# Which partitions of an expert's slot block hold tokens: in order, or in steps of four

## The chip, the cores and the metric

The kernel runs on one core of one Trainium2 chip. The metric is device time in microseconds, the median of three runs, less is better. The core has five compute engines, each with its own instruction stream: TensorE (PE, matmul), VectorE (DVE), ScalarE (ACT), GpSimd (POOL) and SyncE (SP, here only an issuer of transfers). Sixteen DMA engines move data between HBM and the on-chip memory SBUF, which has 128 partitions. "DMA engine" below always means one of these sixteen.

## The reference

Two layers, each a gated token mixer and then a mixture of experts, over 528 tokens (16 learned ones and 512 inputs) of width 1024. The change touches the mixture alone:

```python
pg = softmax(hf @ wg_r + bg_r);  pg_top, g_sel = top_k(pg, 1)           # one group of 4
le = (hf @ we_r + be_r).reshape(N, 4, 8)                                 # 8 experts a group
pe_top, e_sel = top_k(softmax(le[chosen group]), 2)                      # two of its experts
w_e = pe_top / sum(pe_top) * pg_top
for each of the 32 experts:                                              # each a SwiGLU of width 256
    y += c_e * (silu(h @ gate_e) * (h @ up_e)) @ down_e                  # c_e is 0 for tokens not sent there
```

Each token goes to two experts, so a layer sends 2 x 528 = 1056 rows to 32 experts, 33 each on average. The router, worked out on the reference's inputs, gives the experts 0 to 31 these numbers of tokens:

```
first layer   29 28 28 33 39 36 27 28 25 40 32 41 27 29 32 34 45 37 38 33 27 28 23 43 28 33 39 25 38 37 39 35
second layer  34 30 30 28 31 31 31 25 32 48 34 39 33 36 54 38 30 35 34 27 37 36 28 31 26 34 32 30 29 34 33 26
```

## The kernel before

The mixer of a layer ends with normalised token rows in the DRAM tensor `xrow` (528 rows of 4 KB). VectorE then turns the router's logits into two index tables, and the experts follow one after another.

**Slots.** Each expert has a block of 64 slots, and slot p stands in partition p of the gathered tile. A token that an expert takes has a rank there, 0, 1, 2 and so on; `r_` holds it. VectorE compares a constant row `io64` of 64 numbers with each token's rank (L1598 for the gather's table, L1622 for the scatter's): the slot whose number equals the rank gets the token. With `io64` = 0, 1, ..., 63, rank r stands in partition r. The tables `idx` (64 partitions, a column for each expert) and `sct` (128 partitions) then hold a row number for each filled slot, and a number out of bounds for each empty one, which the transfer skips.

**Gather and scatter.** GpSimd issues both, in this form:

```python
pool.indirect_dma_start(xg[0:SLOTS, e % 2, :], None, xrow, IndirectOffsetOnAxis(ap=idx[:, e:e + 1], axis=0), bounds_check=LT - 1, ...)
pool.indirect_dma_start(yrow, IndirectOffsetOnAxis(ap=sct[:, e:e + 1], axis=0), ysb[:, e % 2, :], None, bounds_check=4 * LT - 1, ...)
```

The gather (L2165) brings one 4 KB row to each filled one of 64 partitions. The scatter (L2172) writes an expert's result: 128 partitions of 2 KB, the left half of slot p's row in partition p and the right half in partition 64 + p. Gather e waits until TensorE has transposed the rows of expert e - 2 (two buffers); scatter e - 4 follows it in GpSimd's stream.

**An expert on TensorE.** `gate_up` (L1039, 32 matmuls from the gate and up weights), the transposes of the next expert's rows (L1028), the previous expert's `down` (L1060), and two transposes (L1049). These take all 64 slots, filled or not.

**Weights.** SyncE loads each expert's gate and up weights (L555, 1 MB each, 8 KB for each partition) and its down weights (L561, two loads of 512 KB, 4 KB for each partition) into a ring of six buffers. A buffer is loaded again as soon as `gate_up` (or `down`) of its expert is over. An expert therefore moves 3 MB of weights, 33 x 4 KB gathered and 33 x 4 KB scattered on average.

Of the kernel before, what the change touches and what calls it, by code (L numbers as in the profile page):

```python
# [30 lines left out]
P = 128  # L31
# [17 lines left out]
SLOTS = 64  # L49
XBLK = (2 * LT) // SLOTS  # L50
NBLK = NE + XBLK
# [177 lines left out]
def shape_constants():  # L229

    def rope(hd):
        rot = hd // 4
        inv = np.float32(500000.0) ** (-np.arange(0, rot, 2, dtype=np.float32) / np.float32(rot))
        ang = np.arange(LT, dtype=np.float32)[:, None] * inv[None, :]
        out = np.zeros((P, 2, NT, rot // 2), np.float32)
        for i in range(NT):
            out[:TS[i], 0, i] = np.cos(ang[T0[i]:T0[i] + TS[i]])
            out[:TS[i], 1, i] = np.sin(ang[T0[i]:T0[i] + TS[i]])
        return out.reshape(P, -1)

    s, t = np.arange(P)[:, None], np.arange(P)[None, :]
    lv = np.zeros((P, INNER, BLK), np.float32)
    sb_, tb_ = s % BLK, t[:, 0:BLK]
    lv[:, 0] = sb_ == tb_
    for l in range(1, INNER):
        half = 2 ** (l - 1)
        lv[:, l] = (sb_ // (2 * half) == tb_ // (2 * half)) & (sb_ % (2 * half) < half) & (tb_ % (2 * half) >= half)
    cols = [
        np.eye(P), np.ones((P, P)), (s < t),
        rope(AD), rope(ID),  # L250
        np.broadcast_to(np.arange(64.0), (P, 64)), np.broadcast_to(np.arange(NBLK, dtype=float), (P, NBLK)),
        np.broadcast_to(np.arange(NE, dtype=float), (P, NE)),
        np.broadcast_to(np.arange(NG, 0, -1.0), (P, NG)), np.broadcast_to(np.arange(EPG, 0, -1.0), (P, EPG)),
        np.broadcast_to(SLOTS * np.arange(1.0, KMAX + 1), (P, KMAX)),
        1 + np.arange(P)[:, None] + np.tile(T0, 2)[None, :] + np.repeat([0, LT], NT)[None, :],
        np.arange(P)[:, None] // SLOTS - 2,
        np.broadcast_to(~np.isin(np.arange(LT), T0), (P, LT)),
    ]
    sizes = [c.shape[1] for c in cols]
    return np.concatenate([np.asarray(c, np.float32) for c in cols], 1), sizes, lv.reshape(P, -1)  # L260


def program(nc, a, out):
    _, sizes, _ = shape_constants()
    with ExitStack() as ctx:
        start = {}
# [1975 lines left out]
```

## Time and profile before

| | us |
|---|---|
| median of 3 runs | 1740.31 (1739.37 to 1741.62) |
| profiled execution, its own time | 1751.9 |
| its span, first to last instruction | 1750.3 |

The profiled execution is 11.6 us (0.7%) longer than the median; differences in the trace are carried over to the median as they are. The experts of the first layer stand between about 610 and 870 us of the span, those of the second between about 1467 and 1724 us.

### The profile page before, as it was taken

Reading aid. Unit: us, or ns where it says so; the run is one execution under the profiler, and the core shown is the slowest. Engines: PE = TensorE matmul, PEld = TensorE weight load, DVE = VectorE, ACT = ScalarE, POOL = GpSimd, SP = SyncE. Lnnn points to the kernel's source line nnn. Section 1 sums busy time; section 2 is a strip of 40 time slices with the busy share of each in tenths; the row PEclk is TensorE's granted clock in tenths of the full one; section 3 lists DMA queues with packets and bytes.
Section 4 is the critical chain, followed back from the end, with each engine's and each line's share of the span. In section 5 each row is a group of like instructions: output and inputs, shape, how many; then the busy total and the mean of one; then the engine's idle time right before and its main releaser. Section 6 shows DMA issues by size and latency. Waiting matters only on the chain.

```text
span 1750.3 us, 30305 instructions
## 1 busy us (share of the span) xinstructions
PE 1489.7 (85%) x11834; PEld 1157.7 (66%) x11834; DVE 713.2 (41%) x1718; ACT 589.2 (34%) x1051; POOL 343.4 (20%) x235
## 2 busy tenths in 40 slices
PE   3999976989999599988569999689899986998782
PEld 3878976976776455555358799689678664555451
DVE  5136988044362411111152299851454324111114
ACT  5234454355422011111143355444554120111112
POOL 4201240220300022222132023313003001222210
PEclk8988996989999599999879899789899977999996
DMA  6111240111253799999642023202114377999994
GB/s 228 49 49 49 97 147 9 68 61 67 83 195 120 298 350 387 387 394 391 242 173 96 5 94 121 75 22 102 44 43 139 134 275 264 388 378 396 396 370 170
DMA packets 91990, 321.95 MB, mean 184 GB/s; under 512 B 15376, under 2 KB 15760, under 8 KB 75232
## 3 DMA queue, kind: packets, MB, share of 16 engines
q1 hardware_dynamic: 75376, 289.46, 43.9%
q0 software_dynamic: 10240, 17.33, 3.0%
q10 hardware_dynamic: 6256, 13.51, 2.1%
q8 instruction: 82, 1.34, 0.3%
q14 instruction: 36, 0.29, 0.0%
HBM read 302.49 MB, written 34.01 MB: 192 GB/s over the span
## 4 chain that ended last, share of the span: by engine, by line
PE 54%; SPq 17%; DVE 15%; issue 6%; DMA 4%; ACT 3%; POOL 0%; ACTq 0%; DVEq 0%; POOLq 0%
PE ps L737 15%; PE ps L760 12%; SPq L555 10%; SPq L561 6%; PE ps L1039 5%; PE ps L747 3%; PE ps L980 3%; DMA r<-w_expert_up 2%; PE ps L1060 2%; DVE sc L1373 2%; PE ps L960 2%; PE ps L988 1%; PE ps L728 1%; PE ps L902 1%; PE ps L803 1%
## 5 line engine op out<-in xcount | busy, mean ns | idle before, releaser
L760 PE MATMUL ps<-x_high,chunk_high_a 128*128 128x264 f32 x896 | 266.5, 297 | 8.4 <-POOL gate_up_low L2114 6.3
L760 PE MATMUL ps<-x_high,gate_up_low 128*128 128x264 f32 x896 | 262.6, 293 | 0.0
L760 PE MATMUL ps<-x_low,chunk_high_a 128*128 128x264 f32 x896 | 262.5, 293 | 0.0
L2114 POOL TENSOR_TENSOR gate_up_low<-gu_ring,chunk_high_a 128x1024 fp32r<-128x1024 f32 x56 | 135.7, 2436 | 468.4 <-ACT chunk_high_a L1753 468.4
L760 PEld LDWEIGHTS ps<-x_high,chunk_high_a 128*128 128x128 f32 x896 | 177.3, 198 | 13.8 <-issue 13.3
L760 PEld LDWEIGHTS ps<-x_low,chunk_high_a 128*128 128x128 f32 x896 | 177.4, 198 | 0.0
L760 PEld LDWEIGHTS ps<-x_high,gate_up_low 128*128 128x128 f32 x896 | 177.1, 198 | 0.0
L1659 DVE COPY r<-ps 128x512 f32<-128x512 f32 x64 | 44.2, 691 | 302.6 <-PE ps L1028 302.6
L2165 POOL DMA_INDIRECT r<-xrow,idx x64 | 61.3, 957 | 493.7 <-PE ps L1028 260.4
L737 PE MATMUL ps<-gate_up_low,x_high 128*128 128x512 f32 (+1 forms) x352 | 144.7, 411 | 0.0
L2040 ACT ACTIVATE r<-ps 128x256 f32<-128x256 f32 x64 | 24.5, 383 | 313.7 <-PE ps L1039 313.7
L2172 POOL DMA_INDIRECT yrow<-r,sct x64 | 64.6, 1009 | 149.5 <-ACT r L2051 147.5
L2051 ACT ACTIVATE r<-ps 128x512 f32<-128x512 f32 x64 | 38.2, 597 | 160.9 <-PE ps L1060 160.9
L1039 PE MATMUL ps<-gu_ring,r 128*64 128x256 f32 x640 | 78.5, 401 | 14.6 <-DMA gu_ring<-w_expert_up 13.3
L737 PE MATMUL ps<-chunk_high_a,x_high 128*128 128x512 f32 (+1 forms) x208 | 87.6, 421 | 2.3 <-issue 2.3
L1753 ACT ACTIVATE chunk_high_a<-gu_ring 128x1024 fp32r<-128x1024 f32 x80 | 83.2, 1051 | 8.1 <-PE ps L774 3.5
L1028 PEld LDWEIGHTS ps<-tables,r 64*128 64x128 f32 x512 | 61.2, 200 | 26.6 <-issue 26.6
L2114 POOL TENSOR_TENSOR gate_up_low<-gu_ring,chunk_high_b 128x1024 fp32r<-128x1024 f32 x16 | 37.8, 2384 | 208.2 <-ACT chunk_high_b L1753 208.2
L737 PEld LDWEIGHTS ps<-gate_up_low,x_high 128*128 128x128 f32 (+1 forms) x352 | 66.2, 188 | 18.5 <-issue 1.7
L1485 DVE CUSTOM_DVE_ANT_0 pr<-ps,sc 16x16 f32<-16x16 f32 (+4 forms) x80 | 34.8, 434 | 106.3 <-PE ps L902 106.0
L1665 DVE TENSOR_TENSOR r<-ps,r 128x128 f32<-128x128 f32 x64 | 18.6, 291 | 141.7 <-ACT r L2045 141.7
L1039 PEld LDWEIGHTS ps<-gu_ring,r 128*64 128x64 f32 x640 | 51.3, 144 | 36.7 <-issue 19.4
(337 smaller groups left out, 3025.4 us busy)
## 6 DMA issues: line engine op xcount, KB each, us to landing
gu_ring<-w_in SPq DMA_DIRECT2D x20, 2048.0 KB, 9.2
r<-w_expert_down SPq DMA_DIRECT2D x44, 512.0 KB, 19.2
gu_ring<-w_expert_gate SPq DMA_DIRECT2D x20, 1024.0 KB, 19.2
gu_ring<-w_expert_up SPq DMA_DIRECT2D x20, 1024.0 KB, 24.1
dn_ring<-w_expert_down SPq DMA_DIRECT2D x40, 512.0 KB, 19.0
expert<-w_expert_gate SPq DMA_DIRECT2D x12, 1024.0 KB, 17.5
expert<-w_expert_up SPq DMA_DIRECT2D x12, 1024.0 KB, 23.4
expert<-w_expert_down SPq DMA_DIRECT2D x24, 512.0 KB, 19.1
```

What stands on the lines that cost most here:

```text
L555: sp.dma_start(wgu[b][:, m, :, :], a[name][bass.ds((L * NE + e) * D, D), :].rearrange("(p c) f -> p c f", p=P)).then_inc(sem[f"wg{b}"], 16)
L561: sp.dma_start(wdn[b][j], a["w_expert_down"][bass.ds((L * NE + e) * FF + j * P, P), :]).then_inc(sem[f"wd{b}"], 16)
L737: last = mm(s[0:TS[i], 0:n], x[:, c, T0[i]:T0[i] + TS[i]], w[:, c, :], start=c == 0 and k == 0, stop=c == KC - 1 and k == 2)
L747: last = mm(o[:, lo:hi], lhs(c), rhs(c, lo, hi), start=c == 0, stop=c == nk - 1)
L760: last = mm(o[:, lo:hi], w[:, c, quarter(name, j)], x[:, c, lo:hi], start=c == 0 and k == 0, stop=c == KC - 1 and k == 2)
L980: last = mm(o[:, lo:hi], w[:, j, c * P:(c + 1) * P], y[:, j, lo:hi], start=j == 0 and k == 0, stop=j == 3 and k == 2)
L1028: last = tr(slab(0)[:, u * 512 + c * SLOTS:u * 512 + (c + 1) * SLOTS], xg[0:SLOTS, u, c:D:KC], ident[0:SLOTS, 0:SLOTS])
L1039: last = mm(slab(1)[m * SLOTS:(m + 1) * SLOTS, u * 512:u * 512 + FF], xT[:, u, c, :], wgu[b][:, m, c, :], start=c == 0, stop=c == KC - 1, ...
L1753: A(high[:, :, cols], w[:, :, cols], ACT.Copy).then_inc(sem["part_high"], 1)
L2114: G.tensor_tensor(low[:, :, cols], w[:, :, cols], high[:, :, cols].bitcast(F32), ALU.subtract).then_inc(sem["low_p"], 1)
L2165: pool.indirect_dma_start(xg[0:SLOTS, e % 2, :], None, xrow, bass.IndirectOffsetOnAxis(ap=idx[:, e:e + 1], axis=0), bounds_check=LT - 1, o ...
L2172: pool.indirect_dma_start(yrow, bass.IndirectOffsetOnAxis(ap=sct[:, e:e + 1], axis=0), ysb[:, e % 2, :], None, bounds_check=4 * LT - 1, oo ...
```

## The change

One constant table changes: the 64 numbers of `io64`. Slot p now asks for rank (p mod 4) x 16 + p // 4, so that ranks 0 to 15 stand in partitions 0, 4, 8, ..., 60, ranks 16 to 31 in partitions 1, 5, ..., 61, ranks 32 to 47 in 2, 6, ..., 62 and the rest in 3, 7, ..., 63. Gather and scatter both follow, since both tables are made from `io64`. Each engine executes the same instructions in the same order as before.

```diff
     cols = [
         np.eye(P), np.ones((P, P)), (s < t),
         rope(AD), rope(ID),
-        np.broadcast_to(np.arange(64.0), (P, 64)), np.broadcast_to(np.arange(NBLK, dtype=float), (P, NBLK)),
+        np.broadcast_to((np.arange(SLOTS) % 4) * 16.0 + np.arange(SLOTS) // 4, (P, SLOTS)), np.broadcast_to(np.arange(NBLK, dtype=float), (P, NBLK)),
```

## Rows read from the trace of the kernel before

**Rows 1.** The page: span, TensorE's busy time, the slices' DMA, the DMA queues.

```profile
span 1750.3 us, 30305 instructions
...
PE 1489.7 (85%) x11834; PEld 1157.7 (66%) x11834; DVE 713.2 (41%) x1718; ACT 589.2 (34%) x1051; POOL 343.4 (20%) x235
...
DMA  6111240111253799999642023202114377999994
...
q1 hardware_dynamic: 75376, 289.46, 43.9%
q0 software_dynamic: 10240, 17.33, 3.0%
```

**Rows 2.** Windows of the first layer's experts; the last three columns: clock, DMA share, GB/s.

```profile
640.00:660.00 20.00, 20.00 (x148) 11.18 (x146) 2.95 (x6) 3.44 (x9) 5.43 (x6) 1.00 1.02 393
720.00:740.00 20.00, 19.66 (x147) 11.76 (x148) 2.95 (x6) 3.23 (x9) 5.29 (x6) 1.00 1.02 387
760.00:780.00 20.00, 16.58 (x110) 10.33 (x112) 1.97 (x4) 2.30 (x6) 3.93 (x4) 0.91 1.02 396
800.00:820.00 20.00, 17.61 (x116) 10.60 (x112) 1.96 (x4) 2.30 (x6) 3.93 (x4) 0.89 1.02 397
```

**Rows 3.** The chain that ended last: start us, us, what; both layers' experts.

```profile
676.25 5.19 SPq L555
...
831.01 22.06 DMA r<-w_expert_up
853.32 6.53 PE ps L1039 x32
...
1686.66 21.32 DMA r<-w_expert_up
1708.33 5.36 PE ps L1039 x32
```

**Rows 4.** TensorE's waits, 600 to 875 us: total us, times, longest.

```profile
PE ps L1039 <- DMA r<-w_expert_up: 8.1, 3, 3.8
```

**Rows 5.** The gathers, all 64: the issue's ns, and the transfer's landing.

```profile
L2165 POOL DMA_INDIRECT r<-xrow,idx x64: 934/954/1124, 597.5 to 1687.7; - x64
...
DMA to landing us min/median/max: 3.0/7.0/8.4
```

**Rows 6.** Windows over the second gather of the first layer, with no other transfer running.

```profile
600.55:600.80 0.25, 0.00 (x0) 0.00 (x0) 0.25 (x1) 0.00 (x0) 0.00 (x0) 0.50 1.01 230
600.80:601.20 0.40, 0.00 (x0) 0.00 (x0) 0.37 (x4) 0.00 (x0) 0.00 (x0) 0.50 0.40 144
```

**Rows 7.** A window over the start of expert 30's scatter, first layer, no other transfer running.

```profile
864.67:864.84 0.17, 0.17 (x2) 0.00 (x0) 0.00 (x0) 0.00 (x0) 0.00 (x0) 1.00 0.98 386
```

**Rows 8.** Windows of the end of the second layer's experts.

```profile
1694.00:1696.00 2.00, 2.00 (x10) 0.61 (x10) 0.69 (x1) 0.00 (x0) 0.00 (x0) 1.00 1.02 410
...
1698.00:1700.00 2.00, 2.00 (x20) 1.61 (x22) 0.00 (x0) 0.00 (x0) 0.54 (x1) 1.00 0.96 400
1700.00:1702.00 2.00, 2.00 (x20) 1.40 (x17) 0.00 (x0) 0.27 (x1) 0.00 (x0) 1.00 0.91 372
1702.00:1704.00 2.00, 2.00 (x14) 0.99 (x13) 0.69 (x1) 0.12 (x1) 0.00 (x0) 1.00 0.76 301
1704.00:1706.00 2.00, 0.88 (x6) 0.20 (x2) 0.29 (x1) 0.77 (x2) 0.00 (x0) 1.00 0.28 115
1706.00:1708.00 2.00, 0.00 (x0) 0.00 (x0) 0.00 (x0) 0.00 (x0) 0.98 (x1) 1.00 0.21 84
1708.00:1710.00 2.00, 1.67 (x12) 1.32 (x14) 0.00 (x0) 0.00 (x0) 0.00 (x0) 0.76 0.08 29
1710.00:1712.00 2.00, 2.00 (x13) 1.35 (x12) 0.00 (x0) 0.00 (x0) 0.00 (x0) 0.50 0.02 6
```

**Rows 9.** Timeline: the gather of expert 9, and the transposes that read its rows.

```profile
656.84 0.95 POOL L2165 DMA_INDIRECT r<-xrow,idx  x1 [3.23 <-PE ps L1028]
...
668.63 1.09 PE L1028 MATMUL ps<-tables,r 64*128 64x64 f32 x8
```

## The prediction

> **What bounds the kernel now.** I read the page first. TensorE is busy for 85% of the span, but the slices' DMA row holds two stretches of nines, one in each layer [rows 1], and those are the experts. The whole change lies there: it alters no instruction, only which partitions of a gather and a scatter are filled. So I read the experts by windows next [rows 2]. From 640 us on the sixteen DMA engines stand at a share of 1.02 in each window, that is, all of them work all the time. TensorE is busy for 20.00 of 20 us at first, on weights loaded ahead, but for 16.58 and 17.61 later. The chain of waits says the same [rows 3]: from 676 us it runs through SyncE's weight loads, and it leaves the layer's experts through the last up-weights, issued at 831.01 and landed 22.06 us later, on which the last `gate_up` starts at 853.32. The second layer ends alike, at 1708.33. TensorE waits for such loads up to 3.8 us at a time [rows 4]. The reader should keep: a stage of experts ends when the last DMA engine has moved its share of the last up-weights.
>
> That it is one late engine, and not all sixteen together, shows in the windows of the second layer's end [rows 8]. No loads are left behind the last ones there, and the share falls from 1.02 through 0.76 and 0.28 to 0.08 while the last loads land: engine after engine is done, and TensorE stands still from 1705 to 1708.33 for the last few. Against a share of 1.02 the windows from 1698 to 1710 lose 0.12 + 0.22 + 0.52 + 1.48 + 1.62 + 1.88 = 5.8 us of every engine's time, and the 0.02 of the last window is 0.6 us of one engine, so with those 0.6 us the busiest engine is about 6.4 us behind the mean one. Weights are cut evenly, so gather and scatter must make that lead.
>
> **What decides who moves which row.** Two places show it with nothing else running. The second gather of the first layer is for an expert with 28 tokens [rows 6]. 230 GB/s over 0.25 us is 57.5 KB, 14 rows of 4096 bytes; 144 GB/s over 0.40 us is 57.6 KB, 14 rows again. So 14 engines start a row each, and the same number of rows follows once these are through. With rank r in partition r, partitions 0 to 27 are filled; 14 engines of 16 with two rows each means that an engine takes two neighbouring partitions of the lower 32, and the two engines of 28 to 31 have none. Engines with four neighbours each would have been seven, with four rounds. 64 partitions over 16 engines are four each, so an engine has two more in the upper 32. I take them as the same pair, 32 higher: engine j has 2j, 2j+1, 2j+32 and 2j+33. The scatter is 128 partitions, eight for each engine. Its window starts with 386 GB/s over 0.17 us, 65.6 KB, that is 16 packets of 4 KB in which two neighbours' halves go together [rows 7], so all 16 engines have filled partitions there with 39 tokens. I take groups of four neighbours and the four 32 higher.
>
> The Trainium skill's page "DMA: Bandwidth & Descriptors" (section "The descriptor swizzle") gives such groups, four neighbours and the four 32 above, for a transfer of 128 partitions; nothing in it is about 64. The scatter's window agrees with it, as it would with other splits.
>
> **The change part by part.** *Table and engines' streams:* a constant has other values; no instruction is added or moved, so DVE, POOL, SP and PE cost the same. *Bytes:* the same rows are moved. *Gather:* in the new table engine j's four partitions hold, for even j, ranks of the first two sixteens (p mod 4 is 0 or 1), and for odd j, ranks from 32 on. Nearly all experts have 25 tokens or more, so the even engines get four rows of almost every expert, the odd ones a row now and then. Before, each had two, and the lowest up to four. I count the busiest engine, j = 0. Before: two rows for each of 32 experts, one more if there are 33 tokens (17 experts of the first layer, 15 of the second) and one if there are 34 (14 and 13): 95 and 92 rows. After, it has ranks 0, 16, 8 and 24, so four rows whenever there are 25 tokens: 127 and 128. *Scatter:* in rows of 4 KB (two halves), engine 0 had 92 and 85.5, since partitions 0 to 3 are always filled and 32 to 35 were first among the upper ones. Steps of four give each group two filled partitions out of four first, so it falls to 73.5 and 73. *Both:* 95 + 92 = 187 becomes 200.5, and 177.5 becomes 201. Before, that engine was alone ahead of a mean of 132; now eight engines stand between 174 and 201 and eight below 91.
>
> *Price of a row.* The gather and scatter queue spends 3.0% of 16 x 1750.3 us for 17.33 MB [rows 1], 0.199 us for 4096 bytes, its empty slots included. The weight queue spends 43.9% for 289.46 MB, 0.174 us. A third value comes from the end of the second layer: 6.4 us behind the mean for 177.5 - 132 = 45.5 rows, 0.141 us. I take 0.174, the middle one, and keep 0.141 and 0.199.
>
> *Sum.* The busiest engine gains 13.5 + 23.5 = 37 rows. Those of the first three gathers of a layer fall before the loads saturate the engines, so 29 of 32 count: 37 x 0.91 x 0.174 = 5.9 us, between 4.7 and 6.7. All of it is on the path [rows 3], since the last up-weights land that much later and nothing hides that. I round to 6.0 us: the profiled execution would take 1751.9 + 6.0 = 1757.9, and the median, 11.6 us below it, 1746.3.
>
> *What is covered.* A gather lands later, as an even engine has two more rows to fit between weight packets: 2 x (0.199 + 0.35 for an 8 KB packet at the weight queue's price) = 1.1 us on a landing of at most 8.4 [rows 5]. The gather of expert 9 is issued at 656.84 and read at 668.63, 11.8 us later [rows 9], so 2.3 us are still to spare; without that cover, 1.1 us for each expert would be added. Nothing on GpSimd waits for the landing. The last expert's down-weights stand behind the up-weights and shift with them.
>
> **The rivals.**
> *Same time.* If the sixteen engines share one limit, the eight light engines' early end speeds up the eight heavy ones. For it: 393 GB/s at a share of 1.02, but 410 in a window without gathers [rows 2, 8], so there is something common. If the heavy ones gain that 4% over the last 17 us of a layer (their lead of some 100 rows), that gives back 0.7 us a layer; it would have to be several times as much to bring the sum under 3.5 us. Time: 1740 to 1743.
> *Faster, by easier gathers.* If the common loss of 410 - 393 GB/s, 4% of some 235 us or 9.7 us a layer, comes from sixteen engines that fetch rows at once, eight fetching might halve it: 2 x 4.9 = 9.7 us back against 6.0 lost, 1736.6. It decides from 6.0 us, about 30% of that loss. Against it: the number of rows is the same, and each then stays longer on the queues.
> *Faster, since gathers go by fours.* If the rows of the gather's window were misread and an engine took four neighbours, engine 0 would now have 128 gathered rows a layer, and steps of four would give it 81 and 80. With the scatter's numbers that is 220 to 154.5 and 213.5 to 153, 126 rows less, x 0.91 x 0.174 = 20 us: 1720. By the cited page's groups, carried over to 64 partitions, it would be this case. Two rounds of 14 rows speak against it.
> *Faster a little, since the upper pair belongs to another engine.* If the pair 32 higher went to the neighbour (engine j and the upper pair of j + 1, or j - 1 for odd j), each engine would have two of the first 32 ranks in both layouts. The busiest would go from 181 to 150.5 rows and from 164.5 to 151.5, 43.5 rows less, x 0.91 x 0.174 = 6.9 us: 1733.4. Against it: two engines would then be last together (164.5 and 163 rows in the second layer), and the last full window shows 0.02 x 16 x 2 us = 0.6 us of one engine's work [rows 8], which fits one late engine better than it fits two.
> *Slower by more.* If the scatter goes by pairs too, even engines carry all of it as well: about 128 + 125 rows against 187 and 178, some 141 rows, 22 us, 1762. The window of the scatter doesn't exclude it.
>
> **How the numbers follow.** Forecast (1743.8 to 1749): 0.52. Same time: 0.21. Easier gathers 0.10, by fours 0.04, other upper pair 0.05. Slower by more (from 1749 on): 0.08. I count what differs from 1740.3 by under 0.2%, 3.5 us, as no change, about what this measurement can tell. Slower: 0.52 + 0.08 = 0.60; same 0.21; faster 0.19. The range takes in the bounds of the row's price and the middle of the cases next to it, 1737 to 1753.
>
> **What would show it.** Right: at the end of each layer's experts the DMA share falls to about a half early and stays there, since eight engines are left, where before it fell engine by engine; the last `gate_up` of the first layer starts about 2 us later against the layer's start, that of the second about 4 us; a gather alone shows 8 rows in a round and four rounds; landing grows by about 1 us, and TensorE still waits for no gather. Wrong: an even fall of the share at the end, two rounds of 14 rows as before, or a higher GB/s in the windows from 640 on with an earlier last `gate_up`.

## The result, and the profile after

The changed kernel takes 1751.79 us, median of 9 runs (1747.82 to 1762.81), against 1740.31 of before; over nine runs of each the ratio is 1.0065, with a 95% interval of 1.0047 to 1.0083, so 8 to 14 us slower. The forecast was 1746.3: the sign was right, the size about half.

The spans of the two profiled executions are nearly equal, 1750.0 us here and 1750.3 before. That hides the change. In the profile of before the first `gate_up` of the first layer started at 609.28 us, here at 603.14, before any slot is in use; a second trace with ranks in order (`order_turn0`, below) has it at 603.90. After the last `gate_up` of the second layer 39.7 us are left here, 42.0 before and 40.1 in `order_turn0`, so that part varies without the change too. So I compare the expert stages alone, each from its first `gate_up` to the start of its last one.

The page of the changed kernel: span, TensorE's busy time, the slices' DMA, and the queues of the weights (q1) and of gather and scatter (q0).

```profile
span 1750.0 us, 30305 instructions
...
PE 1488.8 (85%) x11834; PEld 1159.6 (66%) x11834; DVE 714.9 (41%) x1718; ACT 589.4 (34%) x1051; POOL 342.6 (20%) x235
...
DMA  6111240111344699999732023202114376999994
...
q1 hardware_dynamic: 75376, 289.46, 44.2%
q0 software_dynamic: 10240, 17.33, 3.0%
```

Beside [rows 1] one number has moved: the same 289.46 MB of weights, in as many packets, held the engines for 44.2% of the span in place of 43.9%. That is 0.3% of 1750, about 5 us (3 to 7, as the shares are rounded) for each of 16 engines. The queue of gather and scatter itself kept its 3.0%.

The chain that ended last, and from the timeline the last `gate_up` of the first layer (the chain leaves that layer by another way):

```profile
603.14 5.98 PE ps L1039 x32
...
831.63 13.84 SPq L548
845.58 4.04 SPq L561
849.67 9.19 DMA r<-w_expert_down
858.95 1.95 PE ps L1060 x8
...
1463.20 6.03 PE ps L1039 x32
...
1688.59 21.50 DMA r<-w_expert_up
1710.33 3.67 PE ps L1039 x32
```

```profile
850.32 1.55 PE L1039 MATMUL ps<-r 128*64 128x256 f32 x6 [2.02 <-DMA r<-w_expert_up]
```

The stages take 850.32 - 603.14 = 247.2 us and 1710.33 - 1463.20 = 247.1 us. Before they took 853.32 - 609.28 = 244.0, and 241.8 from 1466.53 to 1708.33. So the first is 3.2 us longer, the second 5.3, and both still wait for up-weights at their end. In the first layer the chain now ends with the last down-weights, whose issue begins at 845.58, some 17 us after that of the last up-weights; TensorE waits 1.3 us for them.

Windows of the end of the second layer's experts, to be read beside [rows 8]:

```profile
1694.00:1696.00 2.00, 2.00 (x20) 1.46 (x17) 0.00 (x0) 0.38 (x1) 0.00 (x0) 1.00 1.04 338
1696.00:1698.00 2.00, 2.00 (x10) 0.55 (x9) 0.69 (x1) 0.07 (x1) 0.00 (x0) 1.00 1.01 400
1698.00:1700.00 2.00, 0.18 (x2) 0.00 (x0) 0.29 (x1) 0.70 (x2) 0.59 (x1) 1.00 0.65 266
1700.00:1702.00 2.00, 1.95 (x10) 1.44 (x12) 0.00 (x0) 0.00 (x0) 0.40 (x1) 0.53 0.62 243
...
1706.00:1708.00 2.00, 2.00 (x12) 0.78 (x11) 0.69 (x1) 0.00 (x0) 0.00 (x0) 1.00 0.48 203
1708.00:1710.00 2.00, 0.67 (x4) 0.20 (x2) 0.29 (x1) 0.77 (x2) 0.10 (x1) 1.00 0.45 186
1710.00:1712.00 2.00, 1.67 (x16) 1.39 (x18) 0.00 (x0) 0.00 (x0) 0.87 (x1) 1.00 0.48 191
1712.00:1714.00 2.00, 2.00 (x22) 1.59 (x20) 0.00 (x0) 0.00 (x0) 0.00 (x0) 1.00 0.03 10
```

The reader is to see the shape. Before, the share fell engine by engine, from 1.02 to 0.08 over 10 us. Now half of the engines are done within some two us and the other half works on alone, at a share near 0.5, for 12 us.

But there is a second thing, which the ends don't show. Windows of the stretches in which all engines work, first of the kernel before, then of the changed one (last three columns as in [rows 2]):

```profile
644.00:829.00 185.00, 170.61 (x1196) 99.98 (x1196) 22.98 (x48) 27.56 (x72) 46.31 (x48) 0.96 1.02 390
1502.00:1684.00 182.00, 163.36 (x1172) 96.29 (x1170) 22.87 (x47) 26.44 (x70) 46.25 (x47) 0.98 1.02 388
```

```profile
644.00:829.00 185.00, 167.03 (x1158) 98.19 (x1154) 22.74 (x47) 27.12 (x71) 46.20 (x47) 0.96 1.02 383
1502.00:1684.00 182.00, 163.85 (x1134) 96.53 (x1132) 22.64 (x46) 26.45 (x69) 45.23 (x46) 0.96 1.02 384
```

At the same full share, sixteen busy engines bring 383 and 384 GB/s in place of 390 and 388. A stage of some 237 us then takes 237 x 7/383 = 4.3 us longer in the first layer and 237 x 4/384 = 2.5 us in the second. For the end I add up, over the last 24 us before the last `gate_up` in windows of 2 us, what the share lacks of 1.02: 5.0 and 4.3 us before, 5.2 and 6.3 now, so 0.2 and 2.0 more. Together 6.8 + 2.2 = 9.0 us, against 3.2 + 5.3 = 8.5 in the stages and 11.3 (8 to 14) by the ratio of the medians. By this count about three quarters of the loss is slower traffic while all engines work, and a quarter the late engines that I had forecast.

The split is rough. By layers the count gives 4.3 + 0.2 = 4.5 us where the stage shows 3.2, and 2.5 + 2.0 = 4.5 where it shows 5.3. It rests on one trace of each kernel, 1 GB/s is 0.6 us of a layer, and for the layouts below the same count misses a stage by up to 3.4 us. In the first layer the end also shows too little: loads of the next stage reach the free engines 4 to 5 us before the last `gate_up`, and the share is full again.

```profile
844.00:846.00 2.00, 2.00 (x19) 1.46 (x15) 0.00 (x0) 0.38 (x1) 0.00 (x0) 1.00 0.51 206
846.00:848.00 2.00, 2.00 (x10) 0.62 (x10) 0.69 (x1) 0.00 (x0) 0.00 (x0) 1.00 0.92 291
```

### The profile page after: what moved, and what is told of

It is laid out like the page before. It is cut to its first block, busy times and chain, and to the rows that moved or that the text cites. A ratio compares the mean times of both kernels' runs of the same rounds, so it can differ in the third digit from the quotient of the medians.

```text
span 1750.0 us, 30305 instructions
## 1 busy us (share of the span) xinstructions
PE 1488.8 (85%) x11834; PEld 1159.6 (66%) x11834; DVE 714.9 (41%) x1718; ACT 589.4 (34%) x1051; POOL 342.6 (20%) x235
## 3 DMA queue, kind: packets, MB, share of 16 engines
q1 hardware_dynamic: 75376, 289.46, 44.2%
## 4 chain that ended last, share of the span: by engine, by line
PE 52%; SPq 19%; DVE 15%; issue 7%; DMA 3%; ACT 3%; POOL 0%; ACTq 0%; DVEq 0%; POOLq 0%
PE ps L737 15%; PE ps L760 12%; SPq L555 11%; SPq L561 7%; PE ps L1039 4%; PE ps L980 3%; PE ps L747 3%; DVE sc L1373 2%; PE ps L1060 2%; PE ps L960 2%; PE ps L728 1%; PE ps L988 1%; DMA r<-w_expert_up 1%; PE ps L902 1%; PE ps L803 1%
```

## The experiments

Twelve kernels, each timed in five rounds beside the kernel before on the same chip (its medians there: 1743.94, 1743.57 and 1745.18 us for the three groups of four). "Less" and "more" in us are worked out from the ratio to it. Layouts are changed in the table `io64`, or by a turn of an expert's ranks, which is added to the ranks on VectorE before the comparison (it holds while no expert has over 64 tokens, as here):

```diff
+        np.broadcast_to(10.0 * np.arange(NE) % SLOTS, (P, NE)),            # turn, one number for each expert
...
+                link(tt(turned, s_[:, 0:NT * NE].rearrange("p (i n) -> p i n", n=NE), bc(turn, 1, NT), ALU.add))
...
-                    last = tt(tmpC[:, c], CC[:, c], s_[:, 0:NT * NE].rearrange("p (i n) -> p i n", n=NE), ALU.mult)
+                    last = tt(tmpC[:, c], CC[:, c], turned, ALU.mult)
...
+                link(ts(e_, r_, float(SLOTS), -float(SLOTS), ALU.is_ge, ALU.mult))
+                link(tt(r_, r_, e_, ALU.add))
```

Theory 1 is the prediction's: the stage ends with the busiest engine, and each of its rows more or less costs 0.91 x 0.174 = 0.158 us. Theory 2, the rival: only the spread of a single gather counts, and eight engines with four rows each slow all the others.

All layouts in one table. "Rows" are those of the busiest engine by the counting of the prediction, first and second layer; "GB/s" those of the windows 644 to 829 and 1502 to 1684 us; "idle" what the share lacks of 1.02 at the end, as above (windows over 1.02 count as none); "stage" from the first `gate_up` to the start of the last.

| layout | rows | GB/s | idle, us | stage, us | ratio to before, 95% |
|---|---|---|---|---|---|
| in order (before) | 187, 177.5 | 390, 388 | 5.0, 4.3 | 244.0, 241.8 | 1 |
| steps of four (the change) | 200.5, 201 | 383, 384 | 5.2, 6.3 | 247.2, 247.1 | 1.0065 (1.0047 to 1.0083) |
| `two` | 160.5, 159 | 388, 390 | 0.9, 1.3 | 239.5, 239.1 | 0.9963 (0.9939 to 0.9987) |
| `byengine` | 256, 256 | 370, 371 | 8.5, 10.1 | 260.5, 260.2 | 1.0209 (1.0174 to 1.0244) |
| `four_alt` | 149.5, 146 | 383, 383 | 0.2, 0.6 | 241.2, 240.3 | 1.0002 (0.9981 to 1.0024) |
| `order_turn0` | 187, 177.5 | 390, 389 | 4.8, 4.3 | 244.2, 241.5 | 0.9988 (0.9968 to 1.0009) |
| `order_turn10` | 135, 136 | 380, 381 | 0.3, 0.3 | 242.1, 240.8 | 0.9999 (0.9979 to 1.002) |
| `two_turn10` | 135, 135 | 385, 382 | 0.2, 0.4 | 240.5, 239.5 | 0.9988 (0.9966 to 1.001) |
| `order_half10` | 135, 136 | 385, 386 | 0.3, 0.2 | 240.2, 237.9 | 0.9965 (0.9943 to 0.9988) |
| `two_half10` | 135, 135 | 387, 386 | 0.4, 0.4 | 240.0, 237.7 | 0.9969 (0.9947 to 0.999) |
| `order_odd32` | 187, 177.5 | 387, 388 | 4.3, 4.3 | 244.2, 241.9 | 0.9994 (0.9976 to 1.0011) |
| `order_odd16` | 159, 154 | 384, 385 | 1.1, 1.7 | 241.7, 239.9 | 0.9982 (0.9964 to 1.0) |

A second reading of the traces goes the same way as the GB/s. The time that the weights' packets held each engine, the share of q1 times the span, is 768 or 769 us in order, in `order_turn0` and in `two`, 774 in steps of four, 775 in `four_alt` and `order_turn10`, and 786 in `byengine`, each to within 1 us; the bytes and packets are the same in all. Smaller differences it doesn't follow: `order_odd16`, with 384 and 385 GB/s, has 768 as well.

**Steps of two (`two`).**

```diff
+        np.broadcast_to((np.arange(SLOTS) % 2) * 32.0 + np.arange(SLOTS) // 2, (P, SLOTS)), ...
```

> Ranks in steps of two: slot p holds rank (p mod 2) x 32 + p // 2, so each DMA engine has one of the first 16 ranks and one of the next 16, and then one more. No instruction differs from the kernel before. The busiest engine has 160.5 and 159 rows of gather and scatter in the two layers, before it has 187 and 177.5, with steps of four 200.5 and 201. Theory 1 (the busiest engine sets the end; 0.174 us a row, 29 of 32 experts count): 45 rows less, 7 us faster than before, about 1733. Theory 2 (what costs is that a gather is fetched by eight engines in place of fourteen to sixteen): as before, within 2 us.

Measured: 1736.55 us, 6.4 us less, faster than either kernel. Theory 1 as it stood: at 0.158 us the 26.5 and 18.5 rows fewer are 4.2 and 2.9 us, and the ends lack 4.1 and 3.0 us less. Windows of the end of its second layer:

```profile
1687.00:1689.00 2.00, 2.00 (x13) 0.83 (x12) 0.69 (x1) 0.00 (x0) 0.00 (x0) 1.00 0.97 394
1689.00:1691.00 2.00, 0.72 (x4) 0.20 (x2) 0.29 (x1) 0.77 (x2) 0.05 (x1) 1.00 0.84 348
1691.00:1693.00 2.00, 0.00 (x0) 0.00 (x0) 0.00 (x0) 0.00 (x0) 0.94 (x1) 1.00 0.68 274
```

The share is still at 0.68 just before the last `gate_up` starts at 1693.12, where in order it had been at 0.21 [rows 8]: all engines end nearly together.

**All early ranks on engines 0 to 7 (`byengine`).** Rank is p mod 32 // 2 x 4 + p // 32 x 2 + p mod 2, so the first 32 ranks stand in partitions 0 to 15 and 32 to 47.

> Ranks fill engine after engine: the first four ranks stand in the four partitions of engine 0, the next four in those of engine 1. A gather of 33 rows lies on eight or nine engines, as with steps of four, but they are the same low engines that also carry the scatter: the busiest has 256 rows in each layer, 147.5 more than before together. Theory 1: 23 us slower than before, 1763, and 12 us slower than steps of four. Theory 2: as steps of four, about 1752.

Measured: 1778.17 us, 36.4 more, beyond either theory. That it is about their sum (23 and 11) is chance, since the parts are others: the ends lack 3.5 + 5.8 = 9.3 us more, and 370 and 371 GB/s in place of 390 and 388 cost 237 x 20/370 + 237 x 17/371 = 23.7 us. Windows of its saturated stretches and of its end:

```profile
644.00:829.00 185.00, 158.55 (x1092) 93.35 (x1088) 21.36 (x43) 24.72 (x65) 43.27 (x44) 0.95 1.01 370
1502.00:1684.00 182.00, 156.02 (x1095) 91.85 (x1093) 21.66 (x44) 25.30 (x66) 43.27 (x44) 0.97 1.01 371
...
1719.00:1721.00 2.00, 0.49 (x6) 0.44 (x8) 0.00 (x0) 0.00 (x0) 0.99 (x1) 1.00 0.40 161
1725.00:1727.00 2.00, 2.00 (x19) 1.48 (x16) 0.07 (x1) 0.39 (x1) 0.00 (x0) 1.00 0.26 109
```

Both effects are there: a tail with a quarter of the engines, and 370 GB/s while all of them work.

**Steps of four, odd experts turned by 32 (`four_alt`).** The heavy engines change from expert to expert, but a single gather keeps its eight engines with four rows.

> Steps of four, but the ranks of odd experts are turned by 32, so that the even engines gather for one expert and the odd engines for the next: each gather still lies on eight engines, four rows each, but the busiest engine has 149.5 and 146 rows in the two layers, 69 fewer than before. Three small VectorE instructions are added to the router of each layer, about 1 us each layer. Theory 1: 11 us faster than before less 2 us for the instructions, about 1731. Theory 2: as steps of four plus 2 us, about 1754. In between if both hold.

Measured: 1745.0 us against 1743.94, between the theories. Its tail is gone (0.2 and 0.6 us idle), but it keeps the 383 GB/s of steps of four. Here theory 1 alone falls, and so does theory 2 alone.

**The added instructions alone (`order_turn0`).** A turn of 0 for each expert.

> The control for the turned kernel: ranks in order as before, with the three added VectorE instructions and a turn of 0 for every expert. Both theories: 1 to 3 us slower than before.

Measured: 1742.69 us, no difference. The three instructions cost nothing that shows, and the stages repeat those of before within 0.3 us.

**The turn by 10 e (`order_turn10`, `two_turn10`).** The diff above, in order and with steps of two.

> Ranks in order as before, but expert e's ranks are turned by 10 e modulo 64 (the three added VectorE instructions were seen to cost nothing). A single gather is as before, up to 14 or 16 engines with two to four rows each; over all experts the busiest engine has 135 and 136 rows in place of 187 and 177.5, hardly more than the mean of 132. Theory 1 (a stage of experts ends with the busiest DMA engine, 0.158 us for a row) expects 93.5 x 0.158 = 14.8 us less than the kernel before. Theory 2 (what counts is only how many rows of one gather stand on an engine) expects no change, since that stays as it was.

> Steps of two (all 16 engines take two rows of the first 32 ranks and a third beyond) with the same turn by 10 e modulo 64. The busiest engine has 135 rows in both layers, and no engine has over three rows of a gather with up to 48 tokens. Theory 1 expects 94.5 x 0.158 = 14.9 us less than the kernel before, the same as for the turn alone. Theory 2 expects what steps of two alone gave, 6 us less. If both hold together, 15 us less for the balance and a few more for gathers that are spread a little better.

Measured: 1744.3 and 1742.76 us, no change in either; both expectations of theory 1 (15 us) fall. Windows of `order_turn10`, saturated and at its end:

```profile
644.00:829.00 185.00, 168.88 (x1202) 99.36 (x1200) 23.59 (x48) 27.56 (x72) 47.22 (x48) 0.98 1.02 380
1502.00:1684.00 182.00, 167.63 (x1188) 98.65 (x1184) 22.91 (x47) 27.09 (x72) 46.25 (x47) 0.97 1.02 381
...
1703.00:1705.00 2.00, 1.00 (x6) 0.20 (x2) 0.29 (x1) 0.77 (x2) 0.00 (x0) 1.00 1.03 428
1705.00:1707.00 2.00, 0.00 (x0) 0.00 (x0) 0.00 (x0) 0.00 (x0) 0.98 (x1) 0.77 0.98 395
```

The end is nearly even, 0.98 until the last `gate_up` at 1707.44, and by the idle column that does save 4 to 5 us a layer. The engines brought 380 GB/s all the way there, though, which costs 237 x 10/380 = 6.2 us in the first layer and 237 x 7/381 = 4.4 in the second. A single gather has the same count of rows on the engines as in order, so theory 2 did not foresee this either.

**Without gathered rows (`nog_order`, `nog_four`).** The gather's table is out of bounds in every slot; the experts work on zeros, the scatter still writes.

```diff
-                link(ts(vt[0:SLOTS, 1, 0:NE], v_, 0.5, FAR, ALU.is_lt, ALU.mult))
+                link(ts(vt[0:SLOTS, 1, 0:NE], v_, FAR, FAR, ALU.is_lt, ALU.mult))
```

> As before (ranks in order), but the gather's table is out of bounds in every slot: no row is fetched, the experts work on zeros, and the output is not the reference's. The scatter still writes its rows. What gathers cost in all: by their rows on the busiest engine, (95 + 92) x 0.158 = 30 us less than before, if TensorE does not take over as the bound first; with the slowing of the weight packets around each gather on top, up to 50 us less.

> The same without gathered rows, but with the slots in steps of four. Only the scatter is left to feel the layout: its busiest engine has 73.5 and 73 rows against 92 and 85.5 in order. Theory 1 (the gather pays for steps of four) expects the same time as without gathers in order, or up to 31 x 0.158 = 5 us less. If the scatter (or something else that follows the table) were what steps of four cost, it would be about 11 us slower than the same without gathers in order.

Measured: 1693.97 us (ratio 0.9712, 0.9685 to 0.974) and 1687.97 us (0.9686, 0.966 to 0.9713). So the gathers cost 50 us, and steps of four are not slower without them. Windows of `nog_order` and then of `nog_four`, second layer, and the chain of `nog_order` there:

```profile
1500.00:1640.00 140.00, 140.00 (x1027) 78.72 (x1023) 19.69 (x40) 23.12 (x61) 40.35 (x41) 1.00 1.02 416
1500.00:1630.00 130.00, 130.00 (x948) 72.76 (x948) 18.71 (x38) 21.57 (x57) 37.37 (x38) 1.00 1.02 416
```

```profile
1512.59 3.60 PE ps L1039 x32
1519.46 3.60 PE ps L1039 x32
```

416 GB/s at a full share: without rows to fetch the same engines move 7% more, scatters included. TensorE is busy for 140 of 140 us and starts a `gate_up` every 6.87 us, and waits for loads only at the stage's end, 3.0 us in the first layer. So it holds the stage now, and the 27 us that the first stage loses (244.0 to 217.1) may be less than what a layer's gathers cost the loads. It could also hide a slower scatter in the time of `nog_four`. The loads don't show one, though: 416 GB/s in both kernels, and an end that lacks 0.1 and 0.5 us in steps of four against 0.7 and 1.5 in order. What steps of four cost lies in the gather, not in the scatter.

**The turn inside each half (`order_half10`, `two_half10`).** Ranks are turned by 10 e modulo 32, and ranks under 32 stay under 32; seven VectorE instructions more.

```diff
+                link(ts(turned, rk_, 32.0, 32.0, ALU.is_ge, ALU.mult))
+                link(tt(turned, turned, rk_, ALU.add))
+                link(tt(turned, turned, bc(turn, 1, NT), ALU.add))
...
+                link(ts(e_, r_, 32.0, -32.0, ALU.is_ge, ALU.mult))
+                link(ts(o_, r_, 96.0, -32.0, ALU.is_ge, ALU.mult))
```

Two new theories stand here for the loss of GB/s under a turn; both are in the expectations.

> In order, but expert e's ranks are turned by 10 e modulo 32 inside each half: ranks 0 to 31 stay in partitions 0 to 31, the rest in 32 to 63 (seven VectorE instructions more in a layer). The busiest engine has 135 and 136 rows, as with the turn modulo 64, but a gather's first 32 ranks no longer stand partly below and partly above partition 32. Theory A (the turn modulo 64 won the end of the stage and lost the same in GB/s while all engines work, since its gathers write both halves at a time) expects 390 GB/s in the saturated windows as in order, a full DMA share until the last up-weights, and 2 x 4.3 = 8.6 us less than before. Theory B (engines that are even with each other slow each other) expects 381 to 383 GB/s as with the turn modulo 64, and no change.

> Steps of two with the same turn by 10 e modulo 32 inside each set of 32 ranks; busiest engine 135 rows in both layers. Theory A expects the 388.5 GB/s of steps of two and no late engine at the end: 7 to 8 us less than before, a little better than steps of two alone. Theory B expects 383 GB/s, and about 1 us less than before.

Measured: 1738.93 and 1737.57 us, 6.1 and 5.4 less, both faster than either kernel and not to be told from `two`. Windows of `order_half10`:

```profile
644.00:829.00 185.00, 171.00 (x1204) 99.67 (x1202) 23.88 (x49) 28.33 (x74) 47.56 (x50) 0.97 1.02 385
1502.00:1684.00 182.00, 164.30 (x1175) 96.22 (x1170) 23.30 (x47) 27.53 (x72) 45.24 (x46) 0.99 1.02 386
...
1693.00:1695.00 2.00, 0.00 (x0) 0.00 (x0) 0.00 (x0) 0.00 (x0) 0.98 (x1) 1.00 0.99 401
```

The end is even, and GB/s stands between the two theories: of what the turn modulo 64 lost about half comes back.

**Odd experts turned by 32 or 16, in order (`order_odd32`, `order_odd16`).**

> In order, with the odd experts' ranks turned by 32: their first 32 ranks stand in partitions 32 to 63, on the same engines as before, so the busiest engine keeps 187 and 177.5 rows. Neither half is mixed within the first 32 ranks. Theories A and B both expect no change (390 GB/s). If what costs is a row above partition 32 as such, GB/s falls by about half of the 9 that the turn modulo 64 lost, and the time grows by some 5 us.

> In order, with the odd experts' ranks turned by 16: their first 32 ranks stand in partitions 16 to 47, so eight engines write the lower and eight the upper half at the same time. The busiest engine has 159 and 154 rows, as with steps of two. Theory A expects GB/s to fall by half of what the turn modulo 64 lost, to about 385, which costs 2.8 us a layer, against 3.5 won at its end: 1 to 2 us less than before. Theory B expects 388 to 390 GB/s and the 6 us of steps of two.

Measured: 1741.84 us (no change) and 1739.28 us (3.1 less, its interval reaching to none). By GB/s, 387 and 388 for the first are within 3 of in order, so a row above partition 32 costs little in itself; 384 and 385 for the second are what theory A expects. But `order_half10` with 385 and 386 mixes no halves within the first 32 ranks. So neither A nor B covers all four.

## Why the prediction was right, and where it was off

**Direction and place: right; the time by luck in part.** The experts' stages are longer, their ends show eight engines left over, and without gathers steps of four cost nothing. But 1751.79 us lies above the forecast's own 1743.8 to 1749, in the part of the range that I had kept for "slower by more", whose cause, a scatter by pairs, is not there.

**The term of the busiest engine: right in kind, too large.** I forecast 13.5 x 0.158 = 2.1 us for the first layer and 3.7 for the second; the ends show 0.2 and 2.0 more. In the second layer that is 2.0/23.5 = 0.085 us a row, where from steps of two to order it is 3.0/18.5 = 0.16; in the first the next loads hide a part. My first rival, a limit that all engines share, doesn't explain it. The eight engines that are left, over the 12 us of the tail:

```profile
1698.00:1710.00 12.00, 8.80 (x52) 5.24 (x50) 1.27 (x3) 1.85 (x5) 1.10 (x2) 0.86 0.55 223
```

At a share of 1.02 that would be 223 x 1.02/0.55 = 414 GB/s, no more than the 416 of sixteen engines without gathers. So the light engines' early end doesn't show as a gain of the heavy ones, and why a row costs less here stays open.

**The step that failed: "Bytes: the same rows are moved",** and with it the sum. It held the packets' price fixed and counted only whose they are. The price itself depends on where rows stand: 390 and 388 GB/s became 383 and 384, 6.8 us over both layers, more than the 5.9 that I had for the busiest engine. I had seen the quantity, as 410 against 393 GB/s in windows without and with gathers, and made it the rival "easier gathers", 9.7 us back. What gathers cost the weights does change with the layout, but the sign was wrong: in steps of four they slow the weights more than in order. That the number of engines does it is not shown, as the turn by 10 e leaves each gather as many rows on as many engines as in order, and brought 380.

**The other rivals.** "By fours" (1720) and "the upper pair belongs to another engine" (1733.4) fall with the sign. "The scatter goes by pairs" (1762) falls with the kernels without gathers, where steps of four are not slower than order and end more evenly.

**What would show it.** Half the share early: yes. The last `gate_up` 2 and 4 us later: 3.2 and 5.3, though mostly by the slower traffic. A gather alone in four rounds of eight: the count of engines agrees, clean rounds don't show. Windows over the second gather of the first layer, which fetches 28 rows:

```profile
594.48:594.70 0.22, 0.00 (x0) 0.00 (x0) 0.22 (x1) 0.00 (x0) 0.00 (x0) 0.50 0.67 112
594.70:595.20 0.50, 0.00 (x0) 0.00 (x0) 0.43 (x4) 0.00 (x0) 0.00 (x0) 0.50 0.25 82
595.20:595.40 0.20, 0.00 (x0) 0.00 (x0) 0.17 (x1) 0.00 (x0) 0.00 (x0) 0.50 0.41 164
595.40:595.85 0.45, 0.00 (x0) 0.00 (x0) 0.41 (x2) 0.00 (x0) 0.00 (x0) 0.50 0.10 36
```

112 x 0.22 + 82 x 0.50 + 164 x 0.20 + 36 x 0.45 = 115 KB, the 28 rows in 1.37 us, 22 of them at shares under a half; in order all 28 took 0.65 us [rows 6]. Landing 1.1 us later: only 0.2 to 0.3, from the view of the gather's line, to be read beside [rows 5]:

```profile
DMA to landing us min/median/max: 3.2/7.3/8.7
```

TensorE waits for no gather, as forecast.

## What to carry over

Where a transfer with a row for each partition runs beside saturated weight loads, two things follow from the layout: which engine is last at the end, and how much all engines bring while they work. The first can be counted beforehand; the second has to be measured, and a layout that evens out the first can lose as much by the second, as the turn by 10 e did. Here a plain stride of two, all sixteen engines with two rows of each gather, won the end without losing GB/s, with no instruction added.

## What the runs showed of the hardware

**Gathers cost far more than their bytes.** A layer's 1056 rows are 4.3 MB, 10.4 us at 416 GB/s; without them the first stage is 27 us shorter, and TensorE holds it then. The page of `nog_order` shows where the time was, to be read beside [rows 1]:

```profile
span 1695.1 us, 30305 instructions
...
q1 hardware_dynamic: 75376, 289.46, 43.9%
q0 software_dynamic: 10240, 8.69, 1.5%
```

Over both layers the queue of gather and scatter held each engine 27 us less (3.0% of 1750.3 to 1.5% of 1695.1), and the same packets of the weights 24 us less (43.9% of either span). So about half of the 50 us is weights that go slower beside the gathers. The 416 GB/s are with scatters; no run leaves those out, so what they cost isn't shown.

The Trainium skill's page "SBUF — State Buffer" (section "Door 1: The DMA port swizzle (why `[64,N]` ≈ `[32,N]`)") says that partitions 0 to 63 reach only 8 of 16 ports, some 218 GB/s at most, and that a partition and the one 32 above share a port. The lone gather of [rows 6] doesn't settle it: 230 GB/s in its first 0.25 us is a little over that, 28 rows in all its 0.65 us are 176. By that table `byengine` puts the first 32 ranks on four ports, and it has the lowest GB/s, 370. But in order, steps of two, steps of four and the turn by 10 e all put four of those ranks on each of the eight ports, and they brought 390, 388, 383 and 380: the ports don't explain the change, and no run here moved the rows to partitions above 63.

**Left open.** Why a turn of the ranks costs GB/s (380 modulo 64, 385 inside the halves, 384 by 16 on odd experts, 387 by 32) when each gather keeps its number of rows on an engine. Rows in both halves at once and engines that end together each account for a part at best; nothing here separates them.
